# One diffusion step of a hybrid DeltaNet and Hyena backbone: gate columns as a weight tile, pooling matmuls beside it, and the first two feed-forward products taken channel tile by channel tile

## The chip, the cores and the metric

The kernel runs on one core of a Trainium2 chip. The metric is the device time of one execution in microseconds, the median of several. A core has five engines that run their own instruction lists and meet only at semaphores: TensorE (PE; its weight loads are listed as PEld), VectorE (DVE), ScalarE (ACT), GpSimd (POOL) and SyncE (SP), which here issues all DMAs. TensorE's clock has two levels, 1.2 and 2.4 GHz; the profile gives the granted one as a share of the full.

## The reference, cut to what matters

Two request groups, 1024 sample tokens and 256 prompt tokens, pass through two layers with d = 1024 channels, all in float32:

```
h = rmsnorm(x, norm1) * (1 + sc1) + sh1
layer 0:  proj = h @ w_in
          a = gated DeltaNet(q, k, v, z, ab)     # ab: 16 gate columns, 4 kinds x 4 heads
          b = einsum(d, pool_w) * pool_scale     # d: windowed mean minus u, 4 groups of 128
          y = concat(a, b) @ w_out
layer 1:  y = order-2 Hyena(h @ w_in)            # long filters made by a small sine network
x = x + g1 * y
h = rmsnorm(x, norm2) * (1 + sc2) + sh2
up = h @ ffn_up                                  # 2 x 2816 columns: a, gte
x = x + g2 * ((gelu(conv(a) + bias) * gte) @ ffn_down)
```

From ab come the decay g = -exp(a_log) * softplus(ab + dt_bias) and beta = sigmoid(ab), for both directions. sh, sc and g1, g2 are the modulation vectors, silu(cond) @ ada_w + ada_b.

## The kernel before

Activations lie transposed: 128 channels on the partitions, 1280 tokens in a row, and eight such channel tiles k = 0 to 7. A matrix product must be nearly exact in float32. So each operand is split into a high half, rounded to the fast matmul type (HH for activations), and a low half, the remainder (HL). `product` (line 663) multiplies high by high, high by low and low by high over token chunks of 512, 512 and 256: nine matmuls for one channel tile, 72 for one tile of 128 output columns.

Weights come through a ring (`weight_ring`, line 621): a raw buffer that SyncE fills, then `hi` on ScalarE rounds it (line 647) and `lo` on GpSimd forms the remainder (line 653). There are two rounded pairs; tile i uses pair i % 2, so `hi(i)` waits until TensorE has used tile i - 2. The Hyena and feed-forward rings have a single raw buffer: the load of tile i + 1 waits until tile i is rounded. `early` hands the first two roundings to the norm ahead, which does them before its own work.

*First mixer* (`mixer_even`, line 677). Twenty weight tiles: four pool, four k, four q, four v, four z. Beside the first ones, modulation rows are made from weights that SyncE fetches in halves (`half_rows`). Tile i leaves PSUM bank group i % 2 on ScalarE (lines 906 to 911); behind k, q, v tiles VectorE runs a three-tap convolution (lines 983, 985) and ScalarE a SiLU (line 871). Behind the last z tile, TensorE makes the 16 gate columns, with the activations as the stationary operand: for each of ten token tiles, eight channel tiles and three half products, a matmul with 16 moving columns (line 856). Only then come the gate functions (VectorE lines 1029 to 1040, ScalarE 1015 to 1019), the pooling matmuls in plain float32 (line 1008), their scaling and rounding (1022, 1024) and their low halves (1046). All of this, `part1` and `part2`, must have ended before SyncE loads triangular tables, level masks and states (1101 to 1104), and before the recurrence starts.

*The recurrence* runs ten chunks in two directions, the second direction three stages behind, in an order written out in SCHEDULE: decay, scores, mask, inverse in six levels (r1, u1, ... r6, u6), state, new, out. GpSimd makes a masked matrix for each level (line 1304).

*Norms* (`norm`, line 452). Squares are summed, TensorE spreads the factors over PSUM banks 3 to 5 (line 489), VectorE multiplies each channel tile by them (line 527), ScalarE adds the shift (510) and rounds (513), GpSimd forms the low half (545), or VectorE for tiles 2, 5 and 7 (532). TensorE's first tile behind a norm waits for each channel tile (`h_ready`).

*Feed-forward* (`conv_glu`, line 1516). Items in order: a tile and g tile of each hidden tile j, and after groups of three, the down products. a goes to banks 0 to 2, g to banks 3 to 5. ScalarE evicts a (1651, 1652), VectorE convolves (1702 to 1713), ScalarE applies GELU (1655), VectorE multiplies by g (1717). In layer 0 each a or g tile also carries a slice of layer 1's modulation rows (1610): its weights have one buffer, loaded after the next weight tile's load (1577).

*Hyena* (`mixer_hyena`, line 1840). 24 projection tiles; three of the first five also carry the filter network (`mlp`), whose tables are loaded when the norm has ended.

## Time and profile before

| | |
|---|---|
| time before, median of 3 | 4609.59 us (4608.66 to 4614.04) |
| profiled execution | 4613.63 us, span 4611.8 us |
| PE / PEld busy | 4115.4 (89%) / 3465.3 us (75%) |
| DVE / ACT / POOL busy | 2403.8 (52%) / 1024.9 (22%) / 1155.7 us (25%) |
| granted clock, mean | 0.944 |

Busy time is the time in which an engine works on an instruction; PE and PEld overlap. In timeline rows the first number is the start in us from the span's beginning, the second the length, "x" counts merged instructions, and a bracket tells how long the engine sat idle before and what released it.

### The profile page before, as it was taken

The page shows a single profiled execution, that of the slowest core. Times are in us where ns is not written, and L with a number is a line of the kernel's source. Part 1 is how long each engine was busy: PE and PEld are TensorE (multiplying, and loading weights), DVE is VectorE, ACT ScalarE, POOL GpSimd, SP SyncE. Part 2 cuts the span into 40 slices and gives each one's busy share as a digit, 9 for nine tenths or more (in the row PEclk, how much of TensorE's full clock was granted, in tenths as well). Part 3 has the DMA queues.
Part 4 walks back from the last instruction along what each step waited for, and adds up shares of the span by engine and source line. Part 5 has one row for each costly group of instructions (what it writes and reads, how often), then busy time and mean ns, then how long its engine had stood idle before and what let it go on. Part 6 is the DMA issues. An engine that isn't in the chain of part 4 may idle for free.

```text
span 4611.8 us, 52491 instructions
## 1 busy us (share of the span) xinstructions
PE 4115.4 (89%) x22572; PEld 3465.3 (75%) x22572; DVE 2403.8 (52%) x2654; ACT 1024.9 (22%) x1448; POOL 1155.7 (25%) x579
## 2 busy tenths in 40 slices
PE   5899787887989999999969999987676899999998
PEld 3688677777768888888757777776565688888886
DVE  4372355555234444443547556679983354444453
ACT  3152221212132111111133333311111311111112
POOL 1111233233242222222231000013221422222224
PEclk7999799999889999999979999998888899999999
DMA  6511000000212221212122222241221011111111
GB/s 236 164 36 37 21 1 1 1 19 1 83 37 60 61 66 58 60 60 60 51 87 68 89 89 76 77 154 72 112 103 37 23 37 37 37 38 38 38 38 69
DMA packets 309551, 280.55 MB, mean 61 GB/s; under 512 B 9909, under 2 KB 285830, under 8 KB 305831
## 3 DMA queue, kind: packets, MB, share of 16 engines
q1 hardware_dynamic: 309320, 277.19, 18.3%
q8 instruction: 179, 2.93, 0.3%
q14 instruction: 52, 0.43, 0.0%
HBM read 219.48 MB, written 57.67 MB: 60 GB/s over the span
## 4 chain that ended last, share of the span: by engine, by line
PE 72%; DVE 17%; issue 3%; DMA 3%; ACT 2%; POOL 2%; SPq 1%; POOLq 0%; DVEq 0%; ACTq 0%
PE PS L670 53%; DVE piece L1769 8%; PE PS L1837 5%; DVE piece L1194 3%; PE PS L1165 2%; PE PS L1166 2%; PE PS L1161 2%; PE PS L2010 1%; DMA piece<-in_l_ada_w 1%; PE PS L856 1%; DVE piece L1705 1%; PE PS L1610 1%; DVE piece L2178 1%; DVE piece L2206 0%; ACT piece L510 0%
## 5 line engine op out<-in xcount | busy, mean ns | idle before, releaser
L670 PE MATMUL PS<-piece,piece 128*128 128x512 f32 (+1 forms) x13824 | 2790.4, 362 | 78.0 <-POOL piece L545 35.2
L670 PEld LDWEIGHTS PS<-piece,piece 128*128 128x128 f32 x13824 | 2309.1, 191 | 531.8 <-issue 103.8
L653 POOL TENSOR_TENSOR piece<-piece,piece 128x1024 fp32r<-128x1024 f32 (+1 forms) x204 | 506.0, 2481 | 2544.7 <-ACT piece L647 2544.7
L1837 PE MATMUL PS<-piece,piece 128*128 128x256 f32 x1920 | 441.1, 392 | 126.3 <-DVE piece L2464 111.3
L1705 DVE SCALAR_TENSOR_TENSOR piece<-piece,piece,piece 128x1024 f32<-128x1024 f32 x352 | 534.8, 1519 | 12.6
L1837 PEld LDWEIGHTS PS<-piece,piece 128*128 128x128 f32 x1920 | 376.4, 197 | 186.1 <-DVE piece L2464 114.1
L1725 DVE SCALAR_TENSOR_TENSOR piece<-PS,piece,piece 128x1024 f32<-128x1024 f32 x224 | 187.7, 880 | 416.0 <-PE PS L670 416.0
L647 ACT ACTIVATE piece<-piece 128x1024 fp32r<-128x1024 f32 (+1 forms) x204 | 205.4, 1007 | 660.4 <-PE PS L670 613.7
L1194 DVE TENSOR_TENSOR piece<-piece,PS 128x512 f32<-128x512 f32 x288 | 185.3, 684 | 249.6 <-PE PS L1166 192.3
L1702 DVE TENSOR_SCALAR piece<-piece,piece 128x1024 f32<-128x1024 f32 x44 | 35.8, 813 | 514.8 <-ACT piece L1652 514.8
L1655 ACT ACTIVATE piece<-piece 128x1280 f32<-128x1280 f32 x44 | 56.1, 1275 | 607.5 <-DVE piece L1713 607.5
L1304 POOL TENSOR_TENSOR piece<-piece,piece 128x512 f32<-128x512 f32 x120 | 159.7, 1344 | 123.9 <-PE PS L1161 123.2
L1769 DVE TENSOR_TENSOR piece<-piece 128x512 f32<-128x512 f32 (+2 forms) x168 | 179.1, 1066 | 17.3 <-ACT piece L2429 11.7
L1161 PE MATMUL PS<-piece,piece 128*128 128x128 f32 x960 | 138.1, 288 | 49.6 <-DVE piece L1194 42.8
L1769 DVE SCALAR_TENSOR_TENSOR piece<-piece 128x512 f32<-128x512 f32 (+1 forms) x288 | 165.1, 573 | 9.9
L1161 PEld LDWEIGHTS PS<-piece,piece 128*128 128x128 f32 x960 | 119.1, 195 | 65.5 <-DVE piece L1194 56.2
L2178 DVE TENSOR_TENSOR piece<-piece,PS 128x512 f32<-128x512 f32 x80 | 52.9, 684 | 178.0 <-PE PS L2010 178.0
L2443 POOL TENSOR_TENSOR piece<-piece,piece 128x512 f32<-128x512 f32 x40 | 57.7, 1444 | 339.6 <-DVE piece L2464 339.6
L1651 ACT ACTIVATE piece<-PS 128x1024 f32<-128x1024 f32 x44 | 45.3, 1029 | 401.6 <-PE PS L670 401.6
L1278 ACT ACTIVATE piece<-PS 128x512 f32<-128x512 f32 x120 | 71.7, 597 | 278.4 <-PE PS L1161 278.4
L1671 POOL TENSOR_TENSOR piece<-piece,piece 128x1280 fp32r<-128x1280 f32 x44 | 129.8, 2950 | 1.9 <-ACT piece L1659 1.4
L1166 PE MATMUL PS<-piece,piece 128*128 128x128 f32 x960 | 127.4, 278 | 0.0
(237 smaller groups left out, 3581.8 us busy)
## 6 DMA issues: line engine op xcount, KB each, us to landing
piece<-in_l_ffn_up SPq DMA_DIRECT2D x88, 512.0 KB, 3.6
piece<-in_l_w_in SPq DMA_DIRECT2D x44, 512.0 KB, 3.7
piece<-in_l_ada_w SPq DMA_DIRECT2D x44, 512.0 KB, 5.2
piece<-in_l_ada_w SPq DMA_DIRECT2D x18, 1024.0 KB, 7.9
piece<-in_l_ffn_down SPq DMA_DIRECT2D x48, 384.0 KB, 3.0
piece<-filters_s SPq DMA_DIRECT2D x8, 2176.0 KB, 9.8
filters_s<-piece SPq DMA_DIRECT2D x64, 256.0 KB, 2.0
hyena_tokens<-piece SPq DMA_DIRECT2D x24, 640.0 KB, 4.0
```

The lines of the kernel that those rows point to most:

```text
L647: eng.activation(HI[i % 2][0][:, 0:n], RAW[i % raws][:, 0:n], ACT.Copy).then_inc(*self.ac.did("hi", i))
L653: eng.tensor_tensor(LO[i % 2][0][:, 0:n], RAW[i % raws][:, 0:n], HI[i % 2][1][:, 0:n], ALU.subtract)\
L670: m = eng.matmul(PS[:, bank + b, 0:n], w, x[:, a:a + n], start=first and n_ == 0, stop=last and n_ == 2)
L1161: heads(d, 0, lambda o, hd: eng.matmul(o, lm[:, hd, :], bf["Y"][:, hd, :], start=True, stop=True)).then_inc(*pe.did(f"r{v}", it))
L1166: heads(d, 2, lambda o, hd: eng.matmul(o, bf["X"][:, hd, :], bf["R"][:, hd, :], start=True, stop=True)).then_inc(*pe.did(f"u{v}", it))
L1194: eng.tensor_tensor(out, a, b, op).then_inc(*ve.did(step, it))
L1304: eng.tensor_tensor(bf[f"M{v % 2}"], bf["L"], over(LVM[:, d, v, :], HEADS), ALU.mult).then_inc(*po.did(f"lm{v}", it))
L1671: eng.tensor_tensor(hl, CV[j % 2], hh, ALU.subtract).then_inc(*po.did("lo", j))
L1705: eng.scalar_tensor_tensor(acc, src, w, acc, ALU.mult, ALU.add).then_inc(*ve.did(f"grid{k}", j))
L1725: eng.scalar_tensor_tensor(XT[:, mm, a:a + n], PSF[:, at_:at_ + n], MOD[:, layer, 40 + mm, c:c + 1], XT[:, mm, a:a + n], ALU.mult, ALU.add ...
L1769: f(*args).then_inc(*st.did(f"{tag}{n[0]}", rnd))
L1837: m = eng.matmul(PS[:, bank, o * HC:(o + 1) * HC], M[i][o], rhs[i], start=i == 0, stop=i == 1)
```

## The change

It has three parts.

1. Gate columns and pooling. A twenty-first tile "ab" is put between the v and z tiles: 128 columns of w_in from the first gate column, multiplied like the others. ScalarE copies its first 16 rows to PAD, and in the next tile ten matmuls with a 16 x 16 identity turn them. The twelve pooling matmuls go into tile ab, two behind each of channel tiles 0 to 5, alternating between banks 6 and 7; ScalarE scales each. Gate functions run during the z tiles. Rounding of the pooled rows moves into the first iteration of the recurrence. The triangular tables are loaded at the start, and the recurrence no longer waits for masks and states at its beginning.
2. Feed-forward. Items 0 and 1 are multiplied channel tile by channel tile in turn. Item 1 writes banks 3 to 5, which hold the norm's factors, so VectorE first copies these to SBUF (RSB), and channel tiles 4 to 7 read them there. This copy is in every `norm`, the Hyena one too.
3. Hyena. The norm ahead of it rounds only weight tile 0 early; tile 1 follows the norm.

```diff
-            DIAG, SS, RS = r.take(NT, P), SQ[1][:, 0:NT], psum(3, N)
+            DIAG, SS, RS, RSB = r.take(NT, P), SQ[1][:, 0:NT], psum(3, N), SQ[2]
-            def wait_lo(eng, k):
+            def wait_lo(eng, k, second=False):
+                if second:
+                    eng.wait_ge(ve.sem, ve.at("back"))
...
+                        if k == 4:
+                            eng.tensor_copy(RSB, RS).then_inc(*ve.did("back"))
+                            eng.wait_ge(ve.sem, ve.at("back"))
...
+            AB_TILE = len(tiles)
+            tiles += [("ab", 0, AB_AT)] + [("z", g, 1536 + g * P) for g in range(HEADS)]
...
-                        eng.dma_start(ABW, w_in[:, :, AB_AT:AB_AT + 16]).then_inc(s_small, 16)
+                        eng.dma_start(SQM, A["k_squares"][:, 2 * P:8 * P].rearrange("p (a b) -> p a b", b=P)).then_inc(s_small, 16)
...
+            def pool_piece(eng, q):
+                g, b = POOL_PIECES[q]
+                at, n = CHUNKS[b]
+                if q == 0:
+                    eng.wait_ge(acR.sem, acR.end())
+                    eng.wait_ge(ve.sem, ve.at("pool3.up"))
+                    eng.wait_ge(s_small, 64)
+                if q >= 2:
+                    eng.wait_ge(acP.sem, acP.at(f"p{q - 2}"))
+                eng.matmul(PS[:, 6 + q % 2, 0:n], POW[:, g, :], PO[:, g, at:at + n], start=True, stop=True).then_inc(*peP.did("t", q))
+
+            def pool_scaled(eng, q):
+                g, b = POOL_PIECES[q]
+                at, n = CHUNKS[b]
+                eng.wait_ge(peP.sem, peP.at("t", q))
+                eng.activation(PO[:, g, at:at + n], PS[:, 6 + q % 2, 0:n], ACT.Identity, bias=0.0, scale=vec("l0_pool_scale", g)).then_inc(*acP.did(f"p{q}"))
...
+                        if i == AB_TILE and k < N_P // 2:
+                            pool_piece(eng, 2 * k)
+                            pool_piece(eng, 2 * k + 1)
+                        if i == AB_TILE + 1 and k == KD // 2:
+                            eng.wait_ge(ac.sem, ac.at("p", AB_TILE))
+                            eng.wait_ge(acP.sem, acP.at(f"p{N_P - 1}"))
+                            for c in range(NT):
+                                m = eng.matmul(PS[:, 6, c * 16:(c + 1) * 16], PAD[0:16, c * P:(c + 1) * P], ident[0:16, 0:16], start=True, stop=True)
+                            m.then_inc(*peAB.did("ab"))
...
-                eng.wait_ge(poB.sem, poB.end())
-                eng.wait_ge(acR.sem, acR.end())
-                for c in range(NT):
-                    for k in range(KD):
-                        for n_, (x, w) in enumerate(((HH, ABH), (HL, ABH), (HH, ABL))):
...
-                    if i == 16:
+                    if kind == "ab":
                         silu(eng, 11)
+                        for q in range(N_P):
+                            pool_scaled(eng, q)
+                    if kind == "z" and g == 2:
+                        gates(eng)
...
+            POOL_AT_STAGE = ["u1", "u2", "u3", "u4"]
...
+                    if (d, it) == (0, 0) and stage in POOL_AT_STAGE:
+                        pool_hi(eng, POOL_AT_STAGE.index(stage))
...
+                    if (d, it) == (0, 0) and stage in POOL_AT_STAGE:
+                        pool_lo(eng, POOL_AT_STAGE.index(stage))
...
+                ring.ready(eng, 0)
+                for k in range(KD):
+                    for i in range(2):
+                        h_ready(eng, k, i == 1)
+                        if i == 1 and k == 0:
+                            ring.ready(eng, 1)
+                        w = ring.get(i, shape(items[i]))
+                        m = product(eng, 3 * i, (w[0][:, k, :], w[1][:, k, :]), (HH[:, k], HL[:, k]), k == 0, k == KD - 1)
+                        if k == KD - 1:
+                            m.then_inc(*pe.did("used", i))
+                    if NQ and k in (1, 4):
+                        rows((k - 1) // 3)
+                    if NQ and k == KD - 2:
+                        turn(eng, 0)
...
-            early.update(ac=lambda eng: [ring.hi(eng, i) for i in range(2)], po=lambda eng: [ring.lo(eng, i) for i in range(2)])
+            early.update(ac=lambda eng: ring.hi(eng, 0), po=lambda eng: ring.lo(eng, 0))
...
+                ring.hi(eng, 1)
```

## Rows read from the trace of the kernel before

**Rows 1.** The page's chain that ended last, by line, share of the span.
```profile
PE PS L670 53%; DVE piece L1769 8%; PE PS L1837 5%; DVE piece L1194 3%; PE PS L1165 2%; PE PS L1166 2%; PE PS L1161 2%; PE PS L2010 1%; DMA piece<-in_l_ada_w 1%; PE PS L856 1%; DVE piece L1705 1%; PE PS L1610 1%; DVE piece L2178 1%; DVE piece L2206 0%; ACT piece L510 0%
```

**Rows 2.** Timeline of ScalarE behind the last v tile and last z tile.
```profile
381.50 1.30 ACT L911 ACTIVATE piece<-PS 128x1024 f32<-128x1024 f32 x2 [9.08 <-PE PS L670]
...
390.12 1.36 ACT L871 ACTIVATE piece<-piece 128x1024 f32<-128x1024 f32 x2 [5.13 <-DVE piece L983]
...
437.50 1.30 ACT L908 ACTIVATE piece<-PS 128x1024 f32<-128x1024 f32 x2 [12.71 <-PE PS L670]
```

**Rows 3.** Busy us of PE, PEld, DVE, ACT, POOL, then clock, DMA share, GB/s.
```profile
437.00:485.00 48.00, 48.00 (x243) 47.95 (x241) 0.00 (x0) 1.30 (x2) 0.00 (x0) 0.54 0.04 14
...
513.00:520.00 7.00, 6.45 (x24) 5.23 (x25) 3.67 (x8) 1.83 (x6) 0.00 (x0) 0.54 0.09 23
```

**Rows 4.** Timeline between the gate columns and the recurrence's first instruction.
```profile
486.16 1.28 ACT L1015 ACT_TABLE_LOAD   x1 [47.37 <-DVE piece L1033]
...
492.25 4.93 PE L1008 MATMUL PS<-piece,piece 128*128 128x512 f32 x12 [0.72 <-ACT piece L1022]
...
493.58 8.59 POOL L1046 TENSOR_TENSOR piece<-piece,piece 128x1280 fp32r<-128x1280 f32 x3 [79.36 <-ACT piece L1024]
...
512.63 0.69 DVE L1194 TENSOR_TENSOR piece<-piece,piece 128x512 f32<-128x512 f32 x1 [20.29 <-DMA piece<-in_state_l_bwd]
```

**Rows 5.** Timeline of both feed-forward starts, layer 0 (1373 us) and layer 1.
```profile
1373.57 0.58 SPq L1577 DMA_DIRECT2D piece<-in_l_ada_w  x1
...
1385.63 0.65 PE L1610 MATMUL PS<-piece,piece 128*32 128x128 f32 x16
...
3641.57 9.29 PE L670 MATMUL PS<-piece,piece 128*128 128x512 f32 x36 [8.51 <-POOL piece L545]
3642.66 3.15 DVE L532 SCALAR_TENSOR_TENSOR piece<-piece,piece,piece 128x1024 fp32r<-128x1024 f32 x2 [3.15 <-ACT piece L510]
...
3662.06 1.03 ACT L1651 ACTIVATE piece<-PS 128x1024 f32<-128x1024 f32 x1 [4.15 <-PE PS L670]
...
3664.48 3.32 POOL L653 TENSOR_TENSOR piece<-piece,piece 128x1024 fp32r<-128x1024 f32 x1 [6.93 <-ACT piece L647]
...
3678.20 1.27 ACT L1655 ACTIVATE piece<-piece 128x1280 f32<-128x1280 f32 x1 [12.59 <-DVE piece L1713]
...
3689.98 1.03 ACT L1651 ACTIVATE piece<-PS 128x1024 f32<-128x1024 f32 x1 [7.67 <-PE PS L670]
```

**Rows 6.** Timeline of the Hyena norm's beginning.
```profile
2349.54 1.06 ACT L647 ACTIVATE piece<-piece 128x1024 fp32r<-128x1024 f32 x1 [6.12 <-DMA piece<-in_l_w_in]
2349.56 6.42 DVE L527 SCALAR_TENSOR_TENSOR piece<-piece,piece,PS 128x1024 f32<-128x1024 f32 x8 [4.37 <-PE PS L489]
...
2356.50 1.06 ACT L647 ACTIVATE piece<-piece 128x1024 fp32r<-128x1024 f32 x1 [5.90 <-DMA piece<-in_l_w_in]
```

**Rows 7.** Timeline of TensorE behind its pause at layer 0's last down products.
```profile
2272.46 7.74 PE L670 MATMUL PS<-piece,piece 128*128 128x512 f32 x27 [5.77 <-POOL piece L1671]
```

**Rows 8.** Timeline in the recurrence's first iteration; DMA issues, KB each, us to landing.
```profile
531.14 1.27 POOL L1304 TENSOR_TENSOR piece<-piece,piece 128x512 f32<-128x512 f32 x1
...
532.97 1.16 PE L1161 MATMUL PS<-piece,piece 128*128 128x128 f32 x8 [1.38 <-DVE piece L1194]
...
piece<-in_l_ada_w SPq DMA_DIRECT2D x44, 512.0 KB, 5.2
...
piece<-in_k_level SPq DMA_DIRECT2D x1, 896.0 KB, 5.1
```

**Rows 9.** Timeline of TensorE in the first mixer's first tiles.
```profile
103.83 1.07 PE L738 MATMUL PS<-piece,piece 128*32 128x256 f32 x16 [2.29 <-DMA piece<-in_l_ada_w]
```

**Rows 10.** Groups of VectorE by line and form: xcount, busy us, mean ns.
```profile
L1717 DVE TENSOR_TENSOR piece<-piece,PS 128x1280 f32<-128x1280 f32 x44 | 65.5, 1489 | 59.0 <-ACT piece L1655 59.0
...
L527 DVE SCALAR_TENSOR_TENSOR piece<-piece,piece,PS 128x1024 f32<-128x1024 f32 x24 | 30.5, 1272 | 13.3 <-PE PS L489 13.3
...
L532 DVE SCALAR_TENSOR_TENSOR piece<-piece,piece,piece 128x1024 fp32r<-128x1024 f32 x9 | 19.9, 2210 | 23.2 <-ACT piece L510 23.2
```

More of the change, by code:

```diff
@@ L466, in norm @@
             poS = steps("po_norm_sum", [f"add{k}" for k in range(1, KD)])
-            ve = steps("ve_norm_r", ["inv", "diag"])
+            ve = steps("ve_norm_r", ["inv", "diag", "back"])
             names = []
@@ L691, in mixer_even @@
             PAD, CV = r.take(PADN), r.take(PADN)
-            POW, ABW = r.take(4, P), r.take(KD, 16)
+            POW = r.take(4, P)
             ABS, GG, BT, TA = r.take(NT, 16), r.take(NT, 8), r.take(NT, 8), r.take(NT, 8)
             DTB, ALOG = r.take(8), r.take(8)
-            ABH, ABL = r.half(KD, 16), r.half(KD, 16)
-            SQM, LVM = late.take(6, P), late.take(2, LEVELS, P)
+            SQM, LVM = r.take(6, P), late.take(2, LEVELS, P)
+            assert r.a <= ARENA - 256
             OT = Region(XT_AT, HT_AT).take(HEADS, N)
@@ L779, in mixer_even, with pair @@
             pe = ring.pe
-            acB, poB = steps("ac_abw", ["hi"]), steps("po_abw", ["lo"])
+            POOL_PIECES = [(g, b) for g in range(4) for b in range(len(CHUNKS))]
+            N_P = len(POOL_PIECES)
+            peP = steps("pe_pool", ["t"], N_P)
+            acP = steps("ac_pool", [f"p{q}" for q in range(N_P)] + [f"hi{g}" for g in range(4)])
+            poP = steps("po_pool", ["lo"], 4)
+            acG = steps("ac_gate", ["exp_a", "ln", "sig", "a"])
+            veG = steps("ve_gate", ["copy", "dt", "abs", "g", "ga", "one", "beta"])
+            a_cols = ABS.rearrange("p t (a b c) -> p t a b c", a=2, b=2)
+            def pair(ap):
+                return ap.rearrange("p t (a c) -> p t a c", a=2)
             peAB = steps("pe_ab", ["ab"])
@@ L895, in _ @@
                             eng.wait_ge(acS.sem, acS.end())
+                            eng.wait_ge(peAB.sem, peAB.end())
                         else:
@@ L986, in _ @@
                         m.then_inc(*ve.did(f"conv{i}.{k}"))
[L988 to L1024 removed]
+            part1 = [pe, peAB, ac, acS, ve, ring.ac, ring.po, peN, veN, acN, acR, peB, peBt, acBr, veB]
             @program("ve")
@@ L1097, in _ @@
             def _(eng):
-                ended(eng, *part2)
-                for i in range(2):
-                    eng.wait_ge(s_z[i], 32)
-                eng.dma_start(SQM, A["k_squares"][:, 2 * P:8 * P].rearrange("p (a b) -> p a b", b=P)).then_inc(s_mask, 16)
+                ended(eng, *part1)
                 eng.dma_start(LVM.rearrange("p a b c -> p (a b c)"), A["k_level"]).then_inc(s_mask, 16)
@@ L1238, in _ @@
                         o = OT[:, :, cols(it, d)]
+                        if it == 0:
+                            eng.wait_ge(poP.sem, poP.end())
                         twin = [j for j in range(IT) if chunk(j, 1 - d) == c][0]
@@ L1284, in _ @@
             def _(eng):
-                eng.wait_ge(s_mask, 32)
+                ended(eng, *part1, *part2)
+                eng.wait_ge(s_mask, 16)
                 for stage, d, it in SCHEDULE:
@@ L1585, in _, with rows @@
             def _(eng):
+                def rows(q):
+                    eng.wait_ge(s_aw[2], 16 * (q + 2))
+                    for kk in range(KD):
+                        lane = kk % LANES
+                        m = eng.matmul(PS[32 * lane:32 * lane + 32, 6 + q % 2, 0:P], CW[:, kk, :], QW[:, kk, :], start=kk < LANES, stop=kk >= KD - LANES)
+                    m.then_inc(*peQ.did("rows", q))
+                ring.ready(eng, 0)
+                for k in range(KD):
+                    for i in range(2):
+                        h_ready(eng, k, i == 1)
[9 more added lines that the diff above has]
+                        turn(eng, 0)
                 for i, (kind, j, mp) in enumerate(items):
+                    if i < 2:
+                        continue
                     ring.ready(eng, i)
                     w = ring.get(i, shape(items[i]))
-                    if kind == "a" and j:
+                    if kind == "a":
                         eng.wait_ge(ac.sem, ac.at("line", j - 1))
-                    if kind == "g" and j:
+                    if kind == "g":
                         eng.wait_ge(ve.sem, ve.at("hid", j - 1))
@@ L1606, in _ @@
                             if k == 1 and NQ:
-                                eng.wait_ge(s_aw[2], 16 * (q + 2))
-                                for kk in range(KD):
-                                    lane = kk % LANES
-                                    m = eng.matmul(PS[32 * lane:32 * lane + 32, 6 + q % 2, 0:P], CW[:, kk, :], QW[:, kk, :], start=kk < LANES, stop=kk >= KD - LANES)
-                                m.then_inc(*peQ.did("rows", q))
-                            if k == KD - 2 and NQ and q:
+                                rows(q)
+                            if k == KD - 2 and NQ:
                                 turn(eng, q - 1)
@@ L2140, in _ @@
                 ended(eng, *prev)
-                for n in range(2, n_t):
+                for n in range(1, n_t):
                     ring.lo(eng, n)
```

90 lines of the change are left out of this document (29 added, 61 removed).

## The prediction

> **What bounds the kernel now.** First the page's chain of waits, by engine and line: PE holds 72% of the span and the weight products of line 670 alone 53% [rows 1]. So for most of the time TensorE is the bound, and the change can only gain where TensorE does something other than full-width products, or waits. I looked for such places in the stretches by engine and clock. There are four that the diff touches: the end of the first mixer's projection up to the start of the DeltaNet recurrence, the norm ahead of each feed-forward, and the norm ahead of the Hyena projection. Then I read each in the timeline.
>
> *The gate columns.* The last projection tile leaves TensorE at 437.5 us [rows 2]. Then come 240 matmuls with 16 columns each, 48 us at a granted clock of 0.54 [rows 3]: the array is fed so thinly that the clock falls, and a weight load of 128 columns is paid for 16 columns of work. Behind them three table loads and four small functions on ScalarE, the pooling matmuls, their scaling and rounding on ScalarE, the low halves on GpSimd (a row of 8.59 us for three of the four), the mask and state DMAs, and only at 512.63 the first instruction of the recurrence [rows 4]. From 437.5 to 512.6 is 75.1 us, nothing of it full-width work.
>
> *The feed-forward norms.* TensorE starts on tile 0 as soon as the first rounded channel tile is there (3641.57), and waits for the norm in between; used(0) is at 3662.0, and tile 1 behind it runs at full rate [rows 5]. *The Hyena norm.* ScalarE rounds weight tile 0 at 2349.5, then waits for the DMA of tile 1 to 2356.5, with the norm's own work queued behind it [rows 6].
>
> **The gate part.** One weight tile is added. Four tiles lie between 381.5 and 437.5, 14.0 us each [rows 2]. The twelve pooling matmuls move into it: six of them (twelve instructions) take 4.93 us [rows 4], so twice that less the waits between, 9.0 us; they are paid in TensorE's time, whatever hides them. The ten small transposing matmuls have no row; an instruction of 16 columns costs 48/243 = 0.2 us at half clock [rows 3], 0.1 at full, and a plain f32 matmul shows as two: 20 x 0.1 = 2 us (bounds 1 and 4).
>
> A new wait stands in that tile. The third pooling matmul wants the first result scaled by ScalarE. ScalarE does that only behind the SiLU of the last v tile, which starts at 390.12 and takes 1.36 [rows 2], so the first scaling (0.54 to 0.6 us, 512/1280 of 1.36) ends at about 392.1. TensorE enters the tile at about 381.3 and has two channel steps (2 x 1.75) and two pooling matmuls (1.7) to do: it stands at 386.5, and waits 5.6 us. Queued behind the waiting matmul is all the rest of TensorE's program. After a pause of this size the clock comes back late: behind 5.77 us of idle, 27 matmuls took 7.74 us where 27 x 14.0/72 = 5.25 are due [rows 7], 2.5 us more. Afterwards ScalarE needs 1.2 us per step for two scalings and TensorE 3.2, so there is no second wait.
>
> So the last tile ends at 437.5 + 14.0 + 9.0 + 2.0 + 5.6 + 2.5 = 470.6, ScalarE's SiLU of it takes 1.3 more, and the recurrence starts at 472.0. The table loads and the gates' arithmetic go into the z tiles, where ScalarE has idle stretches of some 12 us before each line-908 row [rows 2]; they would cost 5 us if that cover were gone. Against 512.6 this is 40.6 us less.
>
> In the recurrence three things change. ScalarE comes from SiLU, so its first exponential needs a table, 1.28 us as in the row of the load [rows 4], on the chain; TensorE begins without the long pause, where before it ran at 0.54 with 6.45 of 7 us busy [rows 3], some 3 us at half rate, half of it recovered: these two I set against each other, 0 (bounds -2 and +1). The level masks are loaded beside the last z store; they take 5.1 us alone [rows 8], and GpSimd wants them only behind the first decays, scores and exponentials, so 0.5 for the crowding (0 to 2). The four low halves, 2.9 us each [rows 4], stand in GpSimd's queue in the first iteration. The mask product behind the first one ends at 531.14 + 1.27 = 532.4 [rows 8], and is wanted by TensorE within a microsecond of that; 2.9 us later it holds TensorE up by about 2.3. The later three fall in stretches where one mask product of 1.27 is due per 3 us, and add perhaps 0.7: +3 (bounds +1 and +6). ScalarE's four copies fit into its idle time. The gate part sums to -40.6 + 3.5 = -37.1 us (bounds -44 and -28).
>
> At the start, the squares' table (384 KB) replaces the 64 KB of gate columns ahead of the modulation weights. TensorE waits for these (2.29 us in the second step) [rows 9], and by the masks' row, 896 KB in 5.1 us with its fixed part, 320 KB more are at most 1.8 us; I take +0.9 (0 to 1.8).
>
> **The second feed-forward (no modulation slices in it).** Tile 1's products write the banks in which the norm's factors lie, so its first step waits for the new copy into SBUF. VectorE makes it behind the low half of channel tile 2: 3642.66 + 3.15 = 3645.8, plus 1.49 us, the size of a 1280-column operation out of PSUM [rows 10], = 3647.3. TensorE does one step before that and waits. Then 15 steps of 1.75 = 26.3 us follow without another wait (the norm's last channel tile was there by 3662.0 - 1.75 = 3660.3, and comes some 3 us later), and some 2.2 more for the low clock after this pause, a little under the 2.5 of [rows 7]: used(1) at 3675.8, used(0) one step earlier, 3674.0. Before, used(1) was 3662.0 + 14.0 = 3676.0. Interleaving has filled the norm's gaps and gained nothing yet, since the first step of tile 1 is late.
>
> What it costs comes next. Weight tile 2 goes into the buffer of tile 0, so it can be rounded only after used(0): ScalarE's two evictions, its rounding, GpSimd's low half. Before this took from 3662.0 to 3664.48 + 3.32 = 3667.8, 5.8 us [rows 5], and lay under tile 1. Now tile 1 has 1.75 us left: tile 2 can start at 3679.8, TensorE stands 4.0 us, and the clock takes 2.2 more. Tile 2 ends at 3679.8 + 14.0 + 2.2 = 3696.0, where before it ended at 3690.0 [rows 5]: +6.0 us. Tile 3 isn't late too: its weights are rounded behind the GELU, which came 16.1 us after used(0) [rows 5], so they are there at about 3674.0 + 16.1 + 1.3 + 1.1 + 2.4 = 3695. From then on the old rhythm holds. Bounds: +1.7 with the clock always full, +9 with both pauses dear.
>
> **The first feed-forward** has the same chain and one thing more. The third modulation slice's DMA is issued only when weight tile 2 is rounded (1373.57 in the trace), and its rows are multiplied at 1385.63, 12 us later [rows 5]. Now TensorE is there 3.5 + 2.2 us after that rounding; the load takes 5.2 us to land, after 0.5 for the issue ahead of it [rows 8]. About 1 us more: +7 (bounds +2 and +10).
>
> **The Hyena norm.** With tile 1's rounding taken out, the norm's first channel tile no longer waits: ScalarE could take it at 2351.2, when it is made, instead of 2357.5 [rows 6]: -6.3 us. The new copy stands in VectorE's queue where ScalarE waits for channel tile 4: +1.5. Tiles 4 to 7 are then formed from two operands in SBUF instead of one in PSUM. Line 532 is such an operation, and beside GpSimd it takes 2.2 us for 1024 columns against 1.27 of line 527 [rows 10]; two of the four tiles fall beside GpSimd's low halves with an effect on the chain, 2 x 0.75 = 1.5. The end moves by -6.3 + 1.5 + 1.5 = -3.3 us (bounds -5 and 0); the first matrix products of the filter net hang on the norm's end, and pass it on. Tile 1's rounding now follows the norm, far ahead of its use. The copy and the slower tiles don't count in the feed-forwards, where TensorE has work until after the norm's end.
>
> The Trainium skill ("SBUF — State Buffer", "Who interferes with whom") says that a VectorE instruction with two SBUF inputs takes a port shared with GpSimd, and that the later of the two waits for the whole of the other. By that alone I would add the excess at all four tiles, some 3.8 us, and the Hyena norm would gain only 1; without the rule, 4.8. The rows of line 532, 2.2 against 1.3 us, bear the rule out in kind.
>
> **Sum.** +0.9 - 37.1 + 7 - 3.3 + 6 = -26.5 us. The profiled execution took 4613.6 us (span 4611.8), 4 us above the median of 4609.6; the terms are differences within it and I take them off the median: 4583 us.
>
> **Rivals.**
> 1. *The interleaving costs nothing.* The clock recovers at once, the copy is early and tile 2's rounding is mostly hidden, so each feed-forward comes to -1 to +1 and the sum to about -40: 4569 us. For it speaks that TensorE really waits during these norms; against it that tile 2 shares tile 0's buffer, which is in the code and not a matter of size.
> 2. *The pooling steps lock.* Each pair of pooling matmuls waits for ScalarE at low clock, and the first iteration's GpSimd queue drags on: 6 pairs x 1.2 + 3 us, about +10: 4593 us. ScalarE's 1.2 us per step against TensorE's 3.2 speaks against it.
> 3. *Slower than before.* The feed-forwards don't fall back into their rhythm: with both tiles of a pair ending together, each following pair waits again for rounding. There are 21 more pairs in each of the two layers; from 26.5/42 = 0.63 us a pair onward the change is slower. With 1 us a pair it comes to 4625. Against it: tiles 2 and 3 wait for different things (an eviction, a finished hidden tile) and are pulled apart by 14 us at once.
> 4. *The change doesn't do what it says:* the chain from the last tile to the recurrence was held by something the moved work doesn't touch, so only some microseconds are gained: 4608. The timeline shows no such thing.
>
> **How the numbers follow.** Forecast 0.62, rival 1 0.20, rival 2 0.12, rival 3 0.03, rival 4 0.03. About 0.2% (9 us) is what a measurement can tell from no change. The range 4565 to 4595 holds the forecast with the bounds of its terms, and rivals 1 and 2. Faster 0.94, same 0.03, slower 0.03.
>
> **What would show it.** In the changed profile: the recurrence's first VectorE row near 473 us (plus the 0.9 of the start); one wait of TensorE of 5 to 6 us in the gate tile, for ScalarE's scaling, and a clock below full behind it; a first exponential with a table load; in each feed-forward one wait of TensorE for the copy and one of about 4 us ahead of tile 2, for GpSimd's low half; the Hyena norm's end about 3 us earlier relative to its start. It would be wrong if the gate tile has no wait, if the second wait is missing in the feed-forwards, or if the waits return in later pairs.

## The result and the profile after

The kernel after the change takes 4600.88 us (median of 19 runs, 4587.70 to 4610.33), the kernel before it 4611.06 us (19 runs, 4604.21 to 4615.70). The ratio is 0.9977, 95% interval 0.9970 to 0.9984. That is 10 us faster, where 26.5 were forecast (4583 us; the range began at 4565 and ended at 4595). The sign was right; the size was not, and the median lies outside the range.

| | before | after |
|---|---|---|
| profiled execution | 4613.63 us, span 4611.8 | 4607.42 us, span 4605.6 |
| PE busy | 4115.4 us | 4099.9 us |
| DVE / ACT / POOL busy | 2403.8 / 1024.9 / 1155.7 us | 2421.3 / 1031.5 / 1153.7 us |
| granted clock, mean | 0.944 | 0.946 |

The page's chain by line, which answers to [rows 1] (line 670 is now 675, and line 856 with its 1% is gone):

```profile
PE PS L675 47%; DVE piece L1804 7%; PE PS L1872 5%; DVE piece L1208 3%; PE PS L1178 2%; PE PS L1179 2%; PE PS L1174 2%; PE PS L2045 1%; DVE piece L1740 1%; PE PS L1609 1%; DVE piece L2242 1%; PE PS L1194 0%; DVE piece L2214 0%; DVE piece L2500 0%; POOL piece L658 0%
```

To see where time went, I matched the instructions that both kernels have on TensorE and took, stage by stage, by how much each stage's last one had moved against its first. The table gives that in us: a minus is time gained (the stage's bounds are times of the kernel before). "Again" is a second profile of the same kernel, taken in the experiments below; "others" are the experiment kernels whose code is that of after in this stage.

| stage | before again | after | after again | others | forecast |
|---|---|---|---|---|---|
| start to 380 | -1.8 | +3.8 | -1.9 | -3.8 to +2.2 | +0.9 |
| 380 to 513, gate part | +0.1 | -39.5 | -39.4 | -39.1 to -39.7 | -40.6 |
| 513 to 640, first iteration | 0.0 | +14.3 | +14.2 | +14.3 to +14.6 | +3.5 |
| 640 to 1330, rest of recurrence | -3.8 | -5.6 | -2.3 | -5.7 to +0.9 | 0 |
| 1330 to 1420, first feed-forward | +0.5 | +6.6 | +6.8 | +8.5 to +8.6 | +7 |
| 1420 to 2500, with the Hyena norm | +0.2 | -2.2 | -2.2 | -1.2 to -2.0 | -3.3 |
| 2500 to 2948, Hyena projection | -1.1 | +9.0 | +9.0 | -2.6 to -1.2 (seven), +6.0 to +8.8 (three) | 0 |
| 2948 to 3636 | +1.0 | +0.8 | +0.5 | -1.5 to +3.4, one +7.1 | 0 |
| 3636 to 3720, second feed-forward | +0.2 | +5.7 | +5.9 | +4.7 to +6.2 | +6 |

Some stages scatter between executions: the start, the rest of the recurrence, the Hyena projection and, in one run, what is behind it. The others repeat to a microsecond or two (the first feed-forward of after lies 2 us under that of five kernels with the same code there), and in them the table can be read against the forecast. One term stands out: the first iteration of the recurrence.

*The gate part.* The timeline of after from the last v tile to the recurrence (answers to [rows 2] and [rows 4]):

```profile
385.25 1.30 ACT L963 ACTIVATE piece<-PS 128x1024 f32<-128x1024 f32 x2 [9.07 <-PE PS L675]
...
386.80 1.88 PE L845 MATMUL PS<-piece,piece 128*128 128x512 f32 x4
...
393.86 1.36 ACT L916 ACTIVATE piece<-piece 128x1024 f32<-128x1024 f32 x2 [5.11 <-DVE piece L1029]
...
395.85 2.93 PE L845 MATMUL PS<-piece,piece 128*128 128x256 f32 x4 [5.44 <-ACT piece L851]
...
415.69 1.28 ACT L958 ACTIVATE piece<-PS 16x1024 f32<-16x1024 f32 x2 [2.85 <-PE PS L675]
...
424.28 2.40 PE L895 MATMUL PS<-piece,piece 16*128 16x16 f32 x20
...
449.88 1.28 ACT L855 ACT_TABLE_LOAD   x1
...
475.45 1.30 ACT L960 ACTIVATE piece<-PS 128x1024 f32<-128x1024 f32 x2 [12.62 <-PE PS L675]
...
476.94 0.69 DVE L1208 TENSOR_TENSOR piece<-piece,piece 128x512 f32<-128x512 f32 x1 [20.88 <-ACT piece L960]
...
481.42 1.28 ACT L1284 ACT_TABLE_LOAD   x1 [4.66 <-DVE piece L1208]
```

The one wait in the gate tile is there, 5.44 us and for ScalarE's scaling (5.6 forecast), ScalarE being held by the SiLU of line 916. From 392 to 402 us, behind this wait, the mean granted clock is 0.66: 3.4 us lost, 2.5 forecast. From the last v tile's eviction to the gate tile's it takes 30.4 us (385.25 to 415.69; 14.0 + 9.0 + 5.6 + 2.5 = 31.1 forecast). The transposing matmuls take 2.40 us (2 forecast), the table loads lie in the z tiles, and the recurrence starts 1.5 us behind the start of the last SiLU, with a table load ahead of its first exponential.

*The first iteration.* The same stretch on three engines, and below it TensorE's waits there (total, times, longest):

```profile
499.85 2.05 PE L1174 MATMUL PS<-piece,piece 128*128 128x128 f32 x8 [4.08 <-POOL piece L1324]
501.69 1.06 PE L1166 MATMUL PS<-piece,piece 128*128 128x128 f32 x4
...
502.79 0.60 ACT L1292 ACTIVATE piece<-PS 128x512 f32<-128x512 f32 x1 [0.26 <-PE PS L1166]
503.28 1.26 ACT L1058 ACTIVATE piece<-piece 128x1280 fp32r<-128x1280 f32 x1
...
504.62 2.88 POOL L1062 TENSOR_TENSOR piece<-piece,piece 128x1280 fp32r<-128x1280 f32 x1 [3.19 <-ACT piece L1058]
...
507.46 2.49 POOL L1324 TENSOR_TENSOR piece<-piece,piece 128x512 f32<-128x512 f32 x2
508.87 3.27 PE L1174 MATMUL PS<-piece,piece 128*128 128x128 f32 x16 [4.08 <-POOL piece L1324]
...
512.18 0.60 ACT L1295 ACTIVATE piece<-PS 128x512 f32<-128x512 f32 x1 [1.44 <-PE PS L1174]
512.67 1.26 ACT L1058 ACTIVATE piece<-piece 128x1280 fp32r<-128x1280 f32 x1
...
514.01 2.91 POOL L1062 TENSOR_TENSOR piece<-piece,piece 128x1280 fp32r<-128x1280 f32 x1 [4.06 <-ACT piece L1058]
...
518.29 2.83 PE L1174 MATMUL PS<-piece,piece 128*128 128x128 f32 x16 [2.02 <-POOL piece L1324]
```

```profile
PE PS L1174 <- POOL piece L1324: 11.6, 4, 4.1
```

Read in order: TensorE waits for a masked matrix (line 1324); only when it has gone on can it make what ScalarE copies next (1292 copies the transpose of 1166 in the first turn, 1295 a level product in the later ones), and only behind that copy does ScalarE's program hold the rounding of a pooled row (1058). GpSimd's low half (1062) waits 3.19 us for this rounding, then 4.06, and the masked matrices that TensorE wants next stand behind the low half. That closes a ring. One turn of it takes 9.0 us (499.85 to 508.87), the next 9.4 (to 518.29). Before, a level took 6.1 us, and GpSimd made five masked matrices in one go:

```profile
533.60 6.67 POOL L1304 TENSOR_TENSOR piece<-piece,piece 128x512 f32<-128x512 f32 x5
...
545.43 1.16 PE L1161 MATMUL PS<-piece,piece 128*128 128x128 f32 x8 [0.48 <-DVE piece L1194]
...
551.54 1.16 PE L1161 MATMUL PS<-piece,piece 128*128 128x128 f32 x8 [0.48 <-DVE piece L1194]
```

*The feed-forwards.* Timeline of the second one (answers to [rows 5]), with the copy, the last channel tile, and the wait ahead of weight tile 2:

```profile
3633.28 1.48 DVE L527 COPY piece<-PS 128x1280 f32<-128x1280 f32 x1
...
3634.81 28.08 PE L675 MATMUL PS<-piece,piece 128*128 128x512 f32 x135 [2.13 <-DVE piece L527]
...
3645.01 4.36 DVE L532 SCALAR_TENSOR_TENSOR piece<-piece,piece,piece 128x1024 f32<-128x1024 f32 x2
...
3661.26 1.03 ACT L1686 ACTIVATE piece<-PS 128x1024 f32<-128x1024 f32 x1 [10.29 <-PE PS L675]
...
3663.67 3.25 POOL L658 TENSOR_TENSOR piece<-piece,piece 128x1024 fp32r<-128x1024 f32 x1 [15.77 <-ACT piece L652]
...
3666.98 35.30 PE L675 MATMUL PS<-piece,piece 128*128 128x512 f32 x172 [4.09 <-POOL piece L658]
```

Both waits are as forecast: one for the copy (2.13 us), one of 4.09 us (4.0) for GpSimd's low half of weight tile 2. None comes back in later pairs.

*The Hyena norm.* Its rounding of weight tile 0 is at 2329.36 and its first scaling at 2329.49; the rows from there are shown with the experiment that takes them apart. From the first scaling to the memset behind the norm it takes 31.64 us, where before it took 32.45 (2349.56 in [rows 6] to 2382.01). That is 0.8 us less. The table's stage gained 2.2, and the row pairs behind the norm show where the rest lies, in TensorE's low clock: before, the filter network's first two groups of nine products took 3.57 us each (2387.88 and 2393.27), after 3.31 (2367.15) and then 2.01 (2371.40).

### The profile page after: what moved, and what is told of

The parts are those of the page before. It is cut to its first block, busy times and chain, and to the rows that moved or that the text cites. A ratio compares the mean times of both kernels' runs of the same rounds, so it can differ in the third digit from the quotient of the medians.

```text
span 4605.6 us, 52251 instructions
## 1 busy us (share of the span) xinstructions
PE 4099.9 (89%) x22424; PEld 3442.0 (75%) x22424; DVE 2421.3 (53%) x2657; ACT 1031.5 (22%) x1460; POOL 1153.7 (25%) x579
## 4 chain that ended last, share of the span: by engine, by line
PE 64%; DVE 17%; issue 3%; ACT 2%; POOL 2%; DMA 1%; SPq 0%; POOLq 0%; DVEq 0%; ACTq 0%
PE PS L675 47%; DVE piece L1804 7%; PE PS L1872 5%; DVE piece L1208 3%; PE PS L1178 2%; PE PS L1179 2%; PE PS L1174 2%; PE PS L2045 1%; DVE piece L1740 1%; PE PS L1609 1%; DVE piece L2242 1%; PE PS L1194 0%; DVE piece L2214 0%; DVE piece L2500 0%; POOL piece L658 0%
## 5 line engine op out<-in xcount | busy, mean ns | idle before, releaser
L675 PE MATMUL PS<-piece,piece 128*128 128x512 f32 (+1 forms) x13896 | 2820.5, 363 | 80.9 <-POOL piece L550 25.2
```

The lines of the kernel that those rows point to most:

```text
L675: m = eng.matmul(PS[:, bank + b, 0:n], w, x[:, a:a + n], start=first and n_ == 0, stop=last and n_ == 2)
```

## The experiments

Each ratio is against the kernel before, run in the same job (medians 4608.71, 4610.98 and 4612.01 us).

**e2, low halves of 8 columns.**

```diff
-                eng.activation(HH[:, 4 + g, :], PO[:, g, :], ACT.Copy)
+                eng.activation(HH[:, 4 + g, 0:8], PO[:, g, 0:8], ACT.Copy)
-                eng.tensor_tensor(HL[:, 4 + g, :], PO[:, g, :], HH32[:, 4 + g, :], ALU.subtract)
+                eng.tensor_tensor(HL[:, 4 + g, 0:8], PO[:, g, 0:8], HH32[:, 4 + g, 0:8], ALU.subtract)
```

> The changed kernel in which the four roundings of the pooled rows and their low halves in the recurrence's first iteration are made on 8 of 1280 columns, with every semaphore kept; the other columns of those halves are left out. Theory A (ScalarE's copies and GpSimd's low halves, tied to each other stage by stage, hold up the level masks; 14 us were lost in the trace between the recurrence's start and the end of its first iteration, against 3 forecast): some 11 us faster than the changed kernel, 4590, and no wait of TensorE over 2 us for a level mask (line 1324). Rival B (that loss comes from the table load, the crowded mask DMA and the clock at the start of the recurrence): at most 3 us faster, 4598 or more, and the first iteration as long as in the changed kernel.

4590.35 us, ratio 0.9960 (0.9948 to 0.9972): theory A. The stage from 513 to 640 loses 4.1 us instead of 14.3, and from 470 to 520 us TensorE has no wait for GpSimd left. The two largest sums among its waits there:

```profile
PE PS L1163 <- ACT piece L1288: 3.1, 2, 1.9
PE PS L1174 <- DVE piece L1208: 2.8, 4, 1.4
```

So the pooled rows' rounding and low halves cost 10.2 us, and all else that the change does to this iteration 4.1. Of the 4.1, 2.5 arise between TensorE's level products of e2 at 490.86 and 498.13 us. The granted clock of e2 is 0.66 from 490 to 500 us; that of before is 1.00 in the same part of its iteration (532 to 542). Another 1.6 come at some 561 us, in a window with clock 0.83 (560 to 570 us). In before the low clock of this part comes some 10 us earlier (0.83 from 590 to 600, then 1.00 from 600 to 610), and e2 loses nothing against it there.

**e6, the same work in other places.**

```diff
-            POOL_AT_STAGE = ["u1", "u2", "u3", "u4"]
+            HI_AT, LO_AT = {"start": (0, 1, 2), "mask": (3,)}, {"start": (0, 1), "u5": (2,), "state": (3,)}
...
```

GpSimd's wait for the level masks, not shown, also moves behind its first two low halves.

> All the work stays. ScalarE rounds three pooled rows at the recurrence's start and the fourth at the mask stage, ahead of its level copies; GpSimd forms two low halves at the start, ahead of its wait for the level masks, the third at u5, the fourth at the state stage. Theory A (what the first iteration loses is GpSimd standing behind ScalarE's copies at u1 to u4, with the level masks behind it): the first iteration loses 0 to 4 us instead of 11 to 14, and the time is 7 to 11 us under after's, that is about 4590 to 4593. Rival B (the 12 us of GpSimd's and 4 us of ScalarE's own time cost it, wherever they stand): as after or slower, 4600 or more.

4588.02 us, ratio 0.9952 (0.9939 to 0.9965), 13 us under after and below both theories. The stage itself loses 7.5 us, not 14.3 as in after and not the 0 to 4 of theory A (the rest of the 13 lies in the projection stage, where e6's profile lost nothing). The ring is open (no wait for GpSimd's masks), so the place did cost 6.8 of the 10.2 us. The other 3.4 stay, and most of them can be seen at the start: two of VectorE's operations with both inputs in SBUF run beside the first two low halves and take 5.15 us. The rows of e6, then the same two operations in after:

```profile
472.54 6.20 POOL L1062 TENSOR_TENSOR piece<-piece,piece 128x1280 fp32r<-128x1280 f32 x2 [26.01 <-ACT piece L1058]
...
474.14 5.15 DVE L1208 TENSOR_TENSOR piece<-piece,piece 128x512 f32<-128x512 f32 x2
```

```profile
479.95 1.29 DVE L1208 TENSOR_TENSOR piece<-piece,piece 128x512 f32<-128x512 f32 x2
```

TensorE's first step of the second direction is then 2.9 us later against the recurrence's start than in after.

**e1, the feed-forward tiles in turn, with the copy kept.**

```diff
-                for k in range(KD):
-                    for i in range(2):
+                for i, k in [(i, k) for i in range(2) for k in range(KD)]:
...
```

> The changed kernel with only TensorE's order in the two feed-forwards put back: tile 0 whole, then tile 1. The copy of the norm's factors stays. Theory A (the interleaving costs about 6 us in each layer, because tile 2's rounding waits for used(0)): 12 us faster than the changed kernel, 4589 against its 4601, ratio to the kernel before 0.9952; in the profile no wait for GpSimd's low half ahead of tile 2. Rival B (the loss is not in the order but in the copy and in VectorE's slower tiles beside GpSimd, which stay here): within 3 us of the changed kernel, 4598 to 4604.

4603.33 us, ratio 0.9983 (0.9974 to 0.9991). Theory A fell: undoing the interleaving gained nothing. By time and table it is rival B: the feed-forwards lose 6.0 us (first) and 6.5 (second), as much as with interleaving, by another way. The first tile now ends when the norm ends, and the norm ends later than before, as the last channel tile shows in VectorE's and TensorE's timeline:

```profile
1334.44 4.33 DVE L532 SCALAR_TENSOR_TENSOR piece<-piece,piece,piece 128x1024 f32<-128x1024 f32 x2
...
1342.13 5.51 PE L675 MATMUL PS<-piece,piece 128*128 128x512 f32 x27 [1.99 <-DVE piece L537]
```

**e9, in turn and with no copy in any norm.**

```diff
-                        if k == 4:
-                            eng.tensor_copy(RSB, RS).then_inc(*ve.did("back"))
-                            eng.wait_ge(ve.sem, ve.at("back"))
...
-                            eng.scalar_tensor_tensor(T[k % 4][:, a:a + n], XT[:, k, a:a + n], SCALE_A[:, which, k, j:j + 1], (RSB if k >= 4 else RS)[:, a:a + n],
+                            eng.scalar_tensor_tensor(T[k % 4][:, a:a + n], XT[:, k, a:a + n], SCALE_A[:, which, k, j:j + 1], RS[:, a:a + n],
...
```

TensorE's order is that of e1.

> The first two feed-forward tiles are multiplied one after the other as before, and no norm copies its factors to SBUF; the gate part and the later rounding in Hyena stay. Theory A (the copy, not the order, is what delays the norm's end, and in turn the first tile waits for that end): the shift against before doesn't move in either feed-forward (within 1.5 us), where after loses 6 in each, and Hyena's norm ends 5 to 6 us earlier against its start than after's; in sum about 4583 (17 under after). Rival B (what slows the norm in the feed-forwards is something else, such as ScalarE rounding two weight tiles ahead of it): the feed-forwards still lose 5 to 6 us each, only Hyena's 6 us come back, about 4594.

4580.30 us, ratio 0.9937 (0.9924 to 0.9949): theory A. The feed-forwards move by +0.9 and -0.8 us, and the norm's last channel tile is fast again:

```profile
1333.40 1.66 DVE L527 SCALAR_TENSOR_TENSOR piece<-piece,piece,PS 128x1024 f32<-128x1024 f32 x2
...
1336.35 7.58 PE L670 MATMUL PS<-piece,piece 128*128 128x512 f32 x36 [0.58 <-POOL piece L545]
```

Between e1 and e9 only the copy, what reads it and what waits for it differ, so these are the 6 us.

**e5, tile 1 three channel tiles behind tile 0.**

```diff
-                for k in range(KD):
-                    for i in range(2):
+                for i, k in [(i, s - 3 * i) for s in range(KD + 3) for i in range(2) if 0 <= s - 3 * i < KD]:
...
```

> The changed kernel with tile 1 of each feed-forward running three channel tiles behind tile 0, so that used(0) comes 3 x 1.75 = 5.3 us earlier relative to used(1) and tile 2's rounding (5.8 us) lies under tile 1's last steps. Theory A (the cost of the interleaving is this uncovered rounding with the low clock behind it): 5 to 8 us a layer faster than the changed kernel, 10 to 16 in all, 4585 to 4591, at or a little below the order in turn; the wait ahead of tile 2 is under 1 us. Rival B (what costs is the copy's place and the broken rhythm of the later pairs): within 4 us of the changed kernel.

4593.28 us, ratio 0.9966 (0.9954 to 0.9977). The feed-forwards lose 2.5 and 2.1 us instead of 6.6 and 5.7. With used(0) three steps earlier, the rounding of tile 2 is covered, and the wait of 4 us is gone. What remains is put down to the late norm; no run takes it apart. The gain of some 4 us per layer is under what theory A expected.

**e4, no copy in the Hyena norm alone; e10, the copy made there but not read.**

```diff
-(RSB if k >= 4 else RS)[:, a:a + n]
+(RSB if k >= 4 and which != 2 else RS)[:, a:a + n]
```

This is e10; e4 also leaves out the copy and its wait in this norm.

> The changed kernel without the copy of the norm's factors in the Hyena norm alone, whose channel tiles 4 to 7 read PSUM again. Theory A (the copy of 1.5 us and the two-operand SBUF tiles beside GpSimd took back nearly all of the 5.4 us that the later rounding of weight tile 1 gave at the norm's start): the Hyena norm ends some 5 us earlier relative to its start, 4596 in all. Rival B (the norm's end is set by ScalarE and the rounding, the copy costs its own 1.5 us and no more): 1.5 us faster. Both leave the feed-forwards as they are.

> As after, but in Hyena's norm channel tiles 4 to 7 read the factors in PSUM again; the copy to SBUF is still made. Theory A (the operations with both inputs in SBUF stand behind GpSimd's low halves, up to 4.36 us where before 1.66): the norm ends 3.5 to 5 us earlier than after's, about 4596. Rival B (the copy itself, 1.5 us, and the wait for channel tile 4 behind it are the cost): the norm ends 0 to 1.5 us earlier, 4599 to 4601.

e4: 4589.97 us, ratio 0.9959 (0.9946 to 0.9972), 6 us below theory A. e10: 4600.55 us, 0.9977 (0.9968 to 0.9986). By the time alone e10 would speak for rival B. The timeline says otherwise. VectorE in the Hyena norm of after:

```profile
2329.49 6.42 DVE L532 SCALAR_TENSOR_TENSOR piece<-piece,piece,PS 128x1024 f32<-128x1024 f32 x8 [4.48 <-PE PS L491]
...
2341.34 1.48 DVE L527 COPY piece<-PS 128x1280 f32<-128x1280 f32 x1
2342.85 6.01 DVE L532 SCALAR_TENSOR_TENSOR piece<-piece,piece,piece 128x1024 f32<-128x1024 f32 x6
...
2353.02 4.29 DVE L532 SCALAR_TENSOR_TENSOR piece<-piece,piece,piece 128x1024 f32<-128x1024 f32 x2
...
2361.13 1.13 DVE L2183 MEMSET piece<- 128x1284 f32 x1 [0.53 <-DVE piece L537]
```

and in that of e10:

```profile
2328.74 6.42 DVE L532 SCALAR_TENSOR_TENSOR piece<-piece,piece,PS 128x1024 f32<-128x1024 f32 x8 [3.90 <-PE PS L491]
...
2342.08 4.84 DVE L532 SCALAR_TENSOR_TENSOR piece<-piece,piece,PS 128x1024 f32<-128x1024 f32 x6
...
2351.01 1.66 DVE L532 SCALAR_TENSOR_TENSOR piece<-piece,piece,PS 128x1024 f32<-128x1024 f32 x2
...
2356.50 1.13 DVE L2183 MEMSET piece<- 128x1284 f32 x1 [0.53 <-DVE piece L537]
```

From the first scaling to the memset: after 31.64 us, e10 27.76, e4 26.27 (2326.88 to 2353.15). For the norm itself theory A holds in both. So reading from SBUF costs 3.9 us and the copy 1.5, and rounding tile 1 later gained 32.45 - 26.27 = 6.2. The 3.9 are 1.2 us for channel tiles 4 to 6 (6.01 against 4.84) and 2.6 for tile 7 alone: 4.29 us against 1.66 with PSUM as an operand. GpSimd had begun a low half of 3.01 us just before it, in after:

```profile
2352.82 3.01 POOL L550 TENSOR_TENSOR piece<-piece,piece 128x1280 fp32r<-128x1280 f32 x1 [1.21 <-ACT piece L515]
```

e10's profile lost 8.8 us in the projection stage (below), which e4's did not; that this also holds for the runs behind their medians is not shown.

**e3, the squares' table later; e13, after again; e14, before again.** e3 loads the table behind weight tile 10, the other two are unchanged.

> The squares' table (384 KB) is loaded behind the weights of tile 10 instead of ahead of the first modulation weights; all else is as after. Theory A (the table delays the first modulation slices): the shift against before at 165 us falls from +7 to within 3 us of none, and the time is 3 to 6 us under after's. Rival B (the shift there was scatter between executions, the table costs the forecast 0.9 us or nothing): the time is within 2 us of after's, and TensorE's waits for the modulation weights in the first tiles are as long as before.

> The changed kernel once more, for a second profile. Theory A (the 4.5 us of the start and the 9 us of the stage of Hyena's projection in the first profile are scatter of one execution): the shift against before is under 3 us at 165 us, or over -5 in the projection stage, in at least one of both places. Rival B (they belong to the change): +4 to +5 at 165 us and +8 to +10 from 2400 to 2950 us again.

> The kernel before once more, for a second profile against which the shifts can be read. Theory A (the kernel before has the same kind of scatter): between its two profiles some stage moves by 3 us or more with no change in the code, at the start, in the recurrence behind its first iteration, or in the stage of Hyena's projection. Rival B (only the changed kernel scatters): the two agree within 2 us in every stage, and the 9 us lost in the projection stage by two profiles of the changed kernel are to be put down to the change.

e3: 4594.62 us, ratio 0.9968 (0.9955 to 0.9980); e13: 4605.18 us, e14: 4610.21 us, one run each. At 165 us the shift against before is +4.5 in after, -1.1 in after again with the table where it was, +0.7 in e3, and -1.3 in before again. The table's cost can't be seen; the start is scatter, and e3's 6 us under after, which by the time alone would be theory A, don't come from it.

The projection stage is another matter: after and after again lose 9.0 us each, e3, with the same code there, none. The windows from 2565 to 2575 us of after, then of e3 (columns as in [rows 3]):

```profile
2565.00:2575.00 10.00, 10.00 (x25) 6.93 (x24) 8.26 (x11) 0.00 (x0) 0.00 (x0) 0.50 0.00 0
```

```profile
2565.00:2575.00 10.00, 10.00 (x49) 7.87 (x48) 9.17 (x12) 0.00 (x0) 0.00 (x0) 1.00 0.00 0
```

TensorE is busy throughout in both; in the one the granted clock is 0.50 (1.2 GHz) and half as many matmuls go through, in the other 2.4 GHz. What went before is the same pause, in TensorE's timeline of after and of e3:

```profile
2556.54 2.57 PE L2045 MATMUL PS<-piece,piece 64*128 64x256 f32 x8 [1.50 <-DVE piece L2214]
```

```profile
2558.93 2.26 PE L2046 MATMUL PS<-piece,piece 64*128 64x256 f32 x8 [1.50 <-DVE piece L2215]
```

Behind it the clock is low for some 20 us in after, for 3.4 in e3. Such a stretch of 20 us is there twice in this stage in after, after again, e10 and e11, once in e1, never in e2, e3, e4, e5, e6, e9 and e12, and in neither profile of before (whose longest are 13.7 and 3.4 us). e9 has one just behind this stage, and it is e9 that loses 7.1 us in the next. That two profiles of after agree to 0.1 us speaks for rival B of e13; that seven kernels with the same code there lack it speaks against. The profiled runs of after (4607.42 and 4605.18 us) are also among the slowest of this kernel, and that of e11 (4576.79) is the slowest of its five. Whether the change makes these stretches more frequent, or the place of the pauses falls by chance, stays open.

e14 also shows that before scatters by 3.8 us in the rest of the recurrence, while the first iteration repeats to 0.1 us.

**e11, all that gained; e12, the same with the four low halves at the end of the first iteration.** e11 is e9 with e6's places and e3's table.

```diff
+                    for g in range(4) if (stage, d, it) == ("u6", 1, 0) else ():
+                        pool_lo(eng, g)
```

> The gate part and Hyena's later rounding of after, with the feed-forwards' tiles in turn and no copy of the factors (as in the run before it of that kind, 4580.3 us), the low halves moved ahead of the masks, to u5 and to the state stage (which took 7 us off the first iteration), and the squares' table behind tile 10. Theory A (the parts add): 4580.3 - 7 = 4571 to 4576 us, the first iteration loses 7 to 8 us against before instead of 14.5, the feed-forwards lose nothing, Hyena's norm gains 7. Rival B (a gain in the first iteration is given back by a later wait): 4578 or more.

> As the run ahead of it, but GpSimd forms all four low halves behind its last level mask of the first iteration's second direction, where it stood idle for 26.9 us before. Theory A (only their place in GpSimd's queue costs time, their 12 us none): the first iteration loses about 4 us against before, as with the halves cut to 8 columns, and the time is 3 to 4 us under the run ahead. Rival B (beside VectorE's operations with two inputs in SBUF the halves cost about as much as they do ahead of the masks): 0 to 1 us under it, or over it.

e11: 4568.84 us (4563.48 to 4576.79), ratio 0.9906 (0.9891 to 0.9920): 43 us under before and 32 under after. The parts add, and the median is 2 us below the lower end of theory A. The Hyena norm's stage gains 7.8 us in e9, 6.3 in e11 and 3.4 in e12, all with the same code there, so that part is known to some 4 us only. e12: 4569.85 us, the same ratio: rival B. From 513 to 700 us both lose 7.5. In e12 no low half stands ahead of a mask, but VectorE meets them (`524.18`), where before the same operation took 0.69 (564.79):

```profile
517.87 11.91 POOL L1058 TENSOR_TENSOR piece<-piece,piece 128x1280 fp32r<-128x1280 f32 x4
...
524.18 2.84 DVE L1204 TENSOR_TENSOR piece<-piece,piece 128x512 f32<-128x512 f32 x1
```

```profile
564.79 0.69 DVE L1194 TENSOR_TENSOR piece<-piece,piece 128x512 f32<-128x512 f32 x1
```

## Why the prediction was wrong, point by point

- **Recurrence start: right.** Forecast 40.6 us earlier from the last v tile, measured 39.1 to 39.7 in twelve profiles, with each part that was read within a microsecond or so of its size (the wait 5.44 for 5.6, its low clock 3.4 for 2.5, the transposing matmuls 2.40 for 2). That the start of the kernel would add 0.9 can't be told from its scatter.
- **First iteration: the step that failed, 10.8 us of the 16 missed (14.3 lost, 3.5 forecast).** Of the 10.8, 7.2 belong to the low halves, +3 in the sum and 10.2 by e2. I wrote that the first low half holds TensorE for 2.3 us, that the later three "add perhaps 0.7", and that "ScalarE's four copies fit into its idle time". Each engine had the idle time, 1.26 us here and 2.9 there. But the copy stands in ScalarE's program behind a level copy that waits for TensorE, GpSimd's low half waits for the copy, and TensorE for the mask behind the low half. I priced each insertion by the idle time of its own engine and didn't follow the ring through three queues. e2 (10.2 us gone without the halves) and e6 (6.8 gone by their place alone) show it. The other 3.6 are the rest of this iteration: I had set the table load and the clock at the start against each other, 0, and taken 0.5 for the masks, and e2 loses 4.1, at two places where TensorE's clock is low and that of before is not. Rival 2 named GpSimd's queue, but gave it only 3 us, and tied it to pooling steps that lock, which they didn't.
- **Feed-forwards: right in mechanism and size**, +6.6 to +8.6 for 7 and +4.7 to +6.2 for 6. But I held that the copy and the slower tiles "don't count in the feed-forwards". That is true only of the interleaved order: e1 shows that the order in turn with the copy pays the same 6 us.
- **Hyena norm: the term for the two operands in SBUF was mis-sized.** -6.3 for the rounding measured -6.2, +1.5 for the copy +1.5, and +1.5 for the four tiles +3.9, so the norm gained 0.8 us, not 3.3. The row that I took, 2.2 us for 1024 columns in [rows 10], was a mean over instances with and without GpSimd beside them; the last tile's two operations, 1280 columns, took 4.29 us against 1.66. I also took two of the four tiles. The rule of the Trainium skill that I quoted ("SBUF — State Buffer", "Who interferes with whom") says that a VectorE instruction with two SBUF inputs and a GpSimd instruction that reads SBUF exclude each other. With it I had estimated 3.8 us and a gain of 1. The trace agrees with the rule, 4.29 us where GpSimd had begun its 3.01 just before, and the 3.8 is near the measured 3.9; but two thirds of that came at one tile, not equal parts at four.
- **The projection stage was not in the sum.** Both profiles of after lost 9 us there, with the low clock beside it. How much of it the median of 19 runs holds (they range over 23 us, before's over 11) isn't known.
- Rival 1 fell with the feed-forwards. Rivals 3 and 4 were wrong: no wait came back in later pairs, and the recurrence did start some 40 us earlier.

## What to carry to other kernels

When work is moved into another stage's idle time, walk each moved instruction's wait through the queue that it stands in, and the queue behind it; if the path comes back to where it began, the price is paid once per turn, not once. Freeing PSUM by a copy to SBUF can cost more than the copy: here 1.5 us for it and 3.9 for its readers, most of that where GpSimd worked beside them. And an experiment that undoes one half of a change can show no gain although that half costs, if the other half alone costs as much; undo both.

## What the runs showed of the hardware

- One VectorE operation pair with both tensors in SBUF took 4.3 us beside a low half of GpSimd and 1.66 with one tensor in PSUM; in the recurrence 2.84 against 0.69.
- Behind the same pause of 1.50 us at the same instruction, the granted clock was 1.2 GHz for 3.4 us in one profile (e3) and for some 20 in another (after), with TensorE busy all the time. The four profiles with two such stretches lost 8.8 to 9.1 us in that stage; those of after's code without one gained 1 to 3.
- TensorE's waits for the modulation weights between 30 and 170 us came to 21.5 us in one profile of after and 18.6 in the other (17.0 and 16.9 before), and over all profiles with the table at the start to 16.8 to 21.5; one execution's start is no evidence for 3 us.
